# The heads of the first attention block, taken out of their loop and laid between weight tiles

### What does this kernel compute?

```python
def diff_attention(h, w_qkv, w_o, ..., subln_g, lam_init, cos, sin):
    qkv = h @ w_qkv                                   # 256x1024 @ 1024x3072
    q, k, v = jnp.split(qkv, 3, axis=-1)              # q, k: 8 heads x 2 x 64; v: 8 heads x 128
    q = jnp.concatenate([apply_rope(q[..., :A_ROT], cos, sin), q[..., A_ROT:]], axis=-1)   # A_ROT = 16
    k = jnp.concatenate([apply_rope(k[..., :A_ROT], cos, sin), k[..., A_ROT:]], axis=-1)
    q = q * (A_HEAD_DIM ** -0.5)                      # 0.125
    lam = ...
    def block(qi):
        s = jnp.einsum('bqhcd,bkhcd->bhcqk', qi, k).astype(jnp.float32)
        p = jax.nn.softmax(s, axis=-1)
        w = (p[:, :, 0] - lam * p[:, :, 1]).astype(v.dtype)
        return jnp.einsum('bhqk,bkhe->bqhe', w, v)
    ...
    o = rmsnorm(o, subln_g) * (1.0 - lam_init)        # per head, over its 128 values
    return o.reshape(B_, S, A_N_HEADS * 2 * A_HEAD_DIM) @ w_o
```

### Which lines change?

The loop over heads is removed. All three engines now run one loop over steps 0 to 27, a step for each weight tile (24 of QKV, the first 4 of WO), and tables say which piece of which head stands at which step: scores at steps 6, 8, ... 20, the exponentials a step later, the weighted difference two and its transposes three steps later. The first 16 tiles hold columns of queries and keys of the same two heads together, so each of their chunks is copied, rotated and transposed by itself. Products with V are made for two heads at a time in one PSUM bank, at steps 20, 23, 24 and 26; ScalarE squares and scales them, GpSimd works out the scales, and transposes and WO operand follow per pair of heads. The factor 0.125 goes into the copy of the queries, the maximum is negated by its own instruction. The folds of `ada` are spread anew over the same stretch, and two of its reductions use other banks.

```diff
-LOAD_BEFORE = {**FOLD_AFTER, **{a: 115 for a in range(80, 84)}, 34: 30, 35: 31, 36: 32, 37: 32, 38: 33}
-REDUCE_AFTER = {12: 2, 23: 3, 46: 5, 59: 6, 72: 7, 85: 8, 104: 9, 147: 11}
...
-QK_STEPS_A = (19, 20, 21, 22)
-QK_ORDER_A = (0, 4, 1, 5, 2, 6, 3, 7)
-
-HEADS_A = ((0, 4), (4, 7), (7, 8))
+LOAD_BEFORE = {**FOLD_AFTER, **{a: 115 for a in range(80, 84)}}
+REDUCE_AFTER = {11: 2, 23: 3, 46: 5, 59: 6, 72: 7, 85: 8, 104: 9, 147: 11}
+TAKE_AFTER = {16: 2, 28: 3, 55: 5, 68: 6, 81: 7, 94: 8, 111: 9, 156: 11}
+
+
+TURN_A = (3, 7, 11, 15)
+QK_A = {5: 0, 6: 1, 9: 2, 10: 3, 13: 4, 14: 5, 17: 6, 18: 7}
+SCORE_A = {6 + 2 * h: h for h in range(8)}
+EXP_A = {7 + 2 * h: h for h in range(8)}
+WEIGH_A = {8 + 2 * h: h for h in range(8)}
+WEIGHT_T_A = {9 + 2 * h: h for h in range(8)}
+GATE_DIAG_A, GATE_A = {13: 0, 16: 1}, {15: 0, 19: 1}
+PV_A = {20: 0, 23: 1, 24: 2, 26: 3}
+O_A = {23: 0, 25: 1, 27: 2}
+END_A, LAG_A = 28, 2
 
 CHUNKS_B = (2, 0, 1)
...
-            for m in range(8):
+            for m in range(16):
+                p, u = divmod(m, 4)
+                slot_free(m)
+                v = a_w_qkv[0].rearrange("(k p) n -> p k n", p=P)
+                for half in range(2):
+                    src = v[:, 2 * u:2 * u + 2, half * D + p * HC:half * D + (p + 1) * HC]
+                    sp.dma_start(raw[:, m % RAW, :, half * HC:(half + 1) * HC], src).then_inc(raw_in[m % RAW], 16)
+            for m in range(16, 24):
                 load_wide(m, a_w_qkv[0], m % 4, m // 4 * CH)
-            for turn in range(2):
-                for j in range(LOOP):
-                    load_wide(8 + j, a_w_qkv[0], j % 4, 2 * CH + j // 4 * CH, turn)
             for j in range(8):
                 load_tall(WO_A + j, a_w_o[0], j)
...
 
-            for first, end in HEADS_A:
-                pool.wait_ge(o_sq, end)
-                inv_sqrt(2 * first, 2 * (end - first), P).then_inc(qk_r, 1)
+            for p in range(4):
+                pool.wait_ge(pair_sq, p + 1)
+                f = stat[:, RSTD + 4 * p:RSTD + 4 * p + 4]
+                inv_sqrt(4 * p, 4, P).then_inc(pre_tmp, 1)
+                power[0] += 1
+                pool.wait_ge(pre_tmp, power[0])
+                nc.gpsimd.tensor_tensor(f.rearrange("p (h t) -> p h t", t=2), f.rearrange("p (h t) -> p h t", t=2),
+                                        stat[:, RDEN + 8 * p:RDEN + 8 * p + 8].rearrange("p (h c t) -> p h c t", c=2, t=2)[:, :, 0],
+                                        ALU.mult).then_inc(pair_f, 1)
...
+            def take_pair_chunk(p):
+
+                act.wait_ge(mm_done, QKV_A + 4 * (p + 1))
+                for t in range(T):
+                    c0 = p * CH
+                    nc.scalar.activation(proj[:, t, c0:c0 + HC], bank[2 * (p % 2) + t][:, 0:HC], ACT.Copy, scale=0.125)
+                    last = nc.scalar.activation(proj[:, t, c0 + HC:c0 + CH], bank[2 * (p % 2) + t][:, HC:CH], ACT.Copy)
+                last.then_inc(evac, 1)
+
+            def exp_a(h):
+                act.wait_ge(nmx_ok, h + 1)
+                for c in range(2):
+                    for t in range(T):
+                        n = 4 * h + 2 * c + t
+                        last = nc.scalar.activation(prob_a[:, h % 2, c, t], bank[4 + c][:, t * S:(t + 1) * S], ACT.Exp,
+                                                    bias=stat[:, NMX + n:NMX + n + 1], accum_out=stat[:, DEN + n:DEN + n + 1])
+                last.then_inc(exp_ok, 1)
+
+            def squares_a(p):
+                act.wait_ge(pair_pv, p + 1)
+                for h in (2 * p, 2 * p + 1):
+                    for t in range(T):
+                        c0 = h % 2 * S + t * P
+                        last = nc.scalar.activation(att[:, t, h * P:(h + 1) * P], bank[7][:, c0:c0 + P], ACT.Square,
+                                                    scale=stat[:, RDEN + 4 * h + t:RDEN + 4 * h + t + 1],
+                                                    accum_out=stat[:, SS + 2 * h + t:SS + 2 * h + t + 1])
+                last.then_inc(pair_sq, 1)
+
+            def scale_a(p):
+                act.wait_ge(pair_f, p + 1)
+                for h in (2 * p, 2 * p + 1):
+                    for t in range(T):
+                        c0 = h % 2 * S + t * P
+                        last = nc.scalar.activation(att[:, t, h * P:(h + 1) * P], bank[7][:, c0:c0 + P], ACT.Copy,
+                                                    scale=stat[:, RSTD + 2 * h + t:RSTD + 2 * h + t + 1])
+                last.then_inc(pair_o, 1)
+
+            def operand_a(p):
+                act.wait_ge(o_t, p + 1)
+                nc.scalar.activation(h_hi[:, 2 * p:2 * p + 2], bank[6][:].rearrange("p (k s) -> p k s", k=2), ACT.Copy,
+                                     scale=stat[:, MISC + 6:MISC + 7]).then_inc(o_hi, 1)
+
+            NH = 8
+            for m in range(LAG_A, END_A + LAG_A):
+                if m - 1 in PV_A:
+                    squares_a(PV_A[m - 1])
+                if m in EXP_A:
+                    exp_a(EXP_A[m])
+                split(QKV_A + SPL + m - LAG_A)
+                if m in TURN_A:
+                    take_pair_chunk(m // 4)
+                elif m % 4 == 3 and m < 24:
                     take_chunk(QKV_A, 0, m // 4, m // 4 % 2)
...
+                if m in QK_A:
+                    h = QK_A[m]
+                    act.wait_ge(qk_t, h + 1)
+                    nc.scalar.activation(qkT[:].rearrange("p (a h) s -> p a h s", a=2)[:, :, h],
+                                         bank[7][:].rearrange("p (a s) -> p a s", a=2), ACT.Copy).then_inc(qk_ev, 1)
+                if m in GATE_A:
+                    gate_half(0, GATE_A[m])
+                if m in WEIGHT_T_A:
+                    h = WEIGHT_T_A[m]
                     act.wait_ge(wgt_t, h + 1)
...
+                    nc.scalar.activation((wgtT, wgtT_late)[h // 4][:, h % 4], bank[6][:].rearrange("p (k s) -> p k s", k=2),
                                          ACT.Copy).then_inc(wgt_ev, 1)
...
+                if m - 1 in PV_A:
+                    scale_a(PV_A[m - 1])
+                if m in O_A:
+                    operand_a(O_A[m])
+            operand_a(3)
...
+            def rotate_pair(p):
+
+                v_.wait_ge(evac, p + 1)
+                q = proj[:, :, p * CH:(p + 1) * CH].rearrange("p t (h d) -> p t h d", d=64)[:, :, :, 0:16]
+                for h in range(2):
+                    last = ve.tensor_tensor(rope_t[:, :, :, 8 * h:8 * h + 8], q[:, :, :, 8 - 8 * h:16 - 8 * h],
+                                            rope_a_sb[:, :, 1, 8 * h:8 * h + 8].unsqueeze(2).to_broadcast([P, T, 8, 8]), ALU.mult)
+                link(last)
+                link(ve.tensor_tensor(q, q, rope_a_sb[:, :, 0].unsqueeze(2).to_broadcast([P, T, 8, 16]), ALU.mult))
+                ve.tensor_tensor(q, q, rope_t[:], ALU.add).then_inc(turn_a, 1)
+
+            def max_a(h):
+                v_.wait_ge(sc_ok, h + 1)
+                for c in range(2):
+                    n = NMX + 4 * h + 2 * c
+                    last = ve.tensor_reduce(stat[:, n:n + 2], bank[4 + c][:].rearrange("p (t s) -> p t s", t=2),
+                                            AX.X, ALU.max, negate=True)
+                last.then_inc(nmx_ok, 1)
+
...
+            def operand_a(p):
+                v_.wait_ge(o_hi, p + 1)
+                ve.scalar_tensor_tensor(out=h_lo[:, 2 * p:2 * p + 2], in0=bank[6][:].rearrange("p (k s) -> p k s", k=2),
+                                        scalar=stat[:, MISC + 6:MISC + 7], in1=h_hi[:, 2 * p:2 * p + 2].bitcast(F32), op0=ALU.mult,
+                                        op1=ALU.subtract).then_inc(o_lo, 1)
+
...
+            for m in range(LAG_A, END_A + LAG_A):
+                low(QKV_A + SPL + m - LAG_A)
+                if m in TURN_A:
+                    rotate_pair(m // 4)
+                if m in WEIGH_A:
+                    weigh_a(WEIGH_A[m])
+                if m in SCORE_A:
+                    max_a(SCORE_A[m])
+                if m in GATE_DIAG_A:
+                    gate(0, 16, GATE_DIAG_A[m])
+                if m in O_A:
+                    operand_a(O_A[m])
+            operand_a(3)
...
+            def qk_transposes_a(h):
+
+                pe.wait_ge(turn_a, h // 2 + 1)
+                if h:
+                    pe.wait_ge(qk_ev, h)
+                if h == 4:
+                    pe.wait_ge(ada_col, 3)
+                if h == 6:
+                    pe.wait_ge(gate_ok, 1)
+                for a in range(2):
                     for t in range(T):
...
+                        c0 = h // 2 * CH + a * HC + h % 2 * P
+                        last = nc.tensor.transpose(bank[7][:, a * S + t * P:a * S + (t + 1) * P], proj[:, t, c0:c0 + P], ident[:])
                 last.then_inc(qk_t, 1)
 
...
+            def scores_a(h):
+                pe.wait_ge(qk_ev, h + 1)
+                if h:
+                    pe.wait_ge(exp_ok, h)
+                for c in range(2):
+                    for t in range(T):
```

(217 more changed lines are left out.)

13 lines of the change are left out of this document (5 added, 8 removed).

### What does the profiler show before the change?

The page is one execution under the profiler, slowest core; times in us unless marked ns, Lnnn a source line. Parts: engine busy times, 40 slices in busy tenths (PEclk is TensorE's granted clock), DMA queues, the critical chain, the costliest instruction groups (busy, mean ns, idle before and its releaser), DMA issues.

```text
span 1111.2 us, 12943 instructions
## 1 busy us (share of the span) xinstructions
PE 1021.2 (92%) x4856; PEld 842.6 (76%) x4856; DVE 742.1 (67%) x1049; ACT 540.6 (49%) x869; POOL 50.7 (5%) x92
## 2 busy tenths in 40 slices
PE   3599879999999988799999998999998899999997
PEld 2488667888878776677888786888787678888786
DVE  6688877877865798677765445637454557777653
ACT  1354655544443456356444334665544456555441
POOL 2100010000000401000000001000000000000000
PEclk9999989999999999999999999999999899999999
DMA  8798414998877473437875454656533437655551
GB/s 326 226 388 323 138 58 129 344 323 284 293 263 258 147 239 121 152 114 250 287 223 178 161 189 130 206 173 197 157 116 99 133 109 232 189 172 179 181 189 38
DMA packets 124789, 219.84 MB, mean 198 GB/s; under 512 B 9107, under 2 KB 77960, under 8 KB 124728
## 3 DMA queue, kind: packets, MB, share of 16 engines
q1 hardware_dynamic: 123440, 216.05, 59.5%
q0 software_dynamic: 960, 2.86, 0.9%
q10 hardware_dynamic: 328, 0.12, 0.0%
HBM read 217.94 MB, written 1.05 MB: 197 GB/s over the span
## 4 chain that ended last, share of the span: by engine, by line
PE 83%; DVE 8%; ACT 4%; DMA 2%; issue 2%; POOL 0%; DVEq 0%; SPq 0%; POOLq 0%; ACTq 0%
PE bank L1604 15%; PE bank L1606 15%; PE bank L1605 15%; PE bank L1619 6%; PE bank L1621 6%; PE bank L1620 6%; PE bank L1649 2%; PE bank L1651 2%; PE bank L1650 2%; PE bank L1704 2%; DMA ada<-in_ada_w 2%; ACT w_hi L541 1%; DVE ada_acc L966 1%; PE bank L1636 1%; PE bank L1637 1%
## 5 line engine op out<-in xcount | busy, mean ns | idle before, releaser
L943 DVE TENSOR_TENSOR w_lo<-raw,w_hi 128x1024 fp32r<-128x1024 f32 x312 | 379.1, 1224 | 268.4 <-ACT w_hi L541 268.0
L541 ACT ACTIVATE w_hi<-raw 128x1024 fp32r<-128x1024 f32 x312 | 327.5, 1060 | 422.7 <-PE bank L1606 228.0
L1604 PE MATMUL bank<-w_hi,h_hi 128*128 128x512 f32 x768 | 306.1, 399 | 5.1 <-issue 4.9
L1606 PE MATMUL bank<-w_hi,h_lo 128*128 128x512 f32 x768 | 300.5, 391 | 0.0
L1605 PE MATMUL bank<-w_lo,h_hi 128*128 128x512 f32 x768 | 299.7, 390 | 0.0
L1604 PEld LDWEIGHTS bank<-w_hi,h_hi 128*128 128x128 f32 x768 | 144.8, 189 | 35.4 <-issue 6.4
L1606 PEld LDWEIGHTS bank<-w_hi,h_lo 128*128 128x128 f32 x768 | 144.5, 188 | 31.2
L1605 PEld LDWEIGHTS bank<-w_lo,h_hi 128*128 128x128 f32 x768 | 144.9, 189 | 29.1 <-issue 0.5
L966 DVE SCALAR_TENSOR_TENSOR ada_acc<-ada,cond,ada_acc 128x1024 f32<-128x1024 f32 x70 | 89.5, 1278 | 4.9 <-DMA ada<-in_ada_w 4.6
L1619 PE MATMUL bank<-w_hi,u_hi 128*128 128x512 f32 x216 | 86.2, 399 | 4.4 <-DVE act_u L1263 3.6
L1621 PE MATMUL bank<-w_hi,u_lo 128*128 128x512 f32 x216 | 84.9, 393 | 0.0
(11 more groups left out here) (265 smaller groups left out, 1198.3 us busy)
## 6 DMA issues: line engine op xcount, KB each, us to landing
ada<-in_ada_w SPq DMA_DIRECT2D x96, 512.0 KB, 5.5
raw<-in_f_w_in SPq DMA_DIRECT2D x176, 256.0 KB
raw<-in_w_in SPq DMA_DIRECT2D x46, 512.0 KB
raw<-in_f_w_out SPq DMA_DIRECT2D x44, 512.0 KB
raw<-in_w_up SPq DMA_DIRECT2D x88, 256.0 KB
raw<-in_a_w_qkv SPq DMA_DIRECT2D x24, 512.0 KB
raw<-in_w_down SPq DMA_DIRECT2D x22, 512.0 KB
raw<-in_b_w_qkv SPq DMA_DIRECT2D x12, 512.0 KB
```

The source lines that it names most:

```text
L541: nc.scalar.activation(w_hi[:, m % SPL], raw[:, m % RAW], ACT.Copy).then_inc(hi_done, 1)
L943: ve.tensor_tensor(w_lo[:, m % SPL], raw[:, m % RAW], w_hi[:, m % SPL].bitcast(F32), ALU.subtract).then_inc(lo_done, 1)
L1604: mm(o, hi, w_hi[:, s, k], start=(u == 0 and k == 0), stop=False)
L1606: last = mm(o, lo, w_hi[:, s, k], start=False, stop=(u == 3 and k == 1))
```

### What were the times without the change?

| | |
|---|---|
| time, median of 3 runs | 1112.64 us (1111.01 to 1112.64) |
| time of the profiled execution | 1112.96 us |
| its span in the profile | 1111.2 us |
| busy TensorE (PE) | 1021.2 us, 92% |
| busy VectorE (DVE) | 742.1 us, 67% |
| busy ScalarE (ACT) | 540.6 us, 49% |
| busy GpSimd (POOL) | 50.7 us, 5% |
| moved by DMA | 219.84 MB, mean 198 GB/s |
| chain that ended last | PE 83%, DVE 8%, ACT 4%, DMA 2%, issue 2% |

### What did the forecast say?

TensorE was taken to bound the kernel to the end of QKV, then the head chain through VectorE and ScalarE; 17 - 4 - 7 leaves 6 to 7 us gained, so 1105.5 us, range 1097 to 1112.

### Faster or slower?

The kernel now needs 2.3% more time.

The changed kernel takes 1140.07 us (median of 4 runs, 1138.85 to 1140.96) against 1112.64 us. The ratio is 1.0233, with a 95% interval of 1.0207 to 1.0259: slower by some 27 us, where 7 us of gain were forecast.

A forecast was written before the change was run, and what follows sets the result against it.

The forecast's parts named there:

- Some 25 us of TensorE work replace a stretch of 42 us: 17 us to gain.: Between last QKV and first WO product: 42 us removed, 25 us TensorE work added; 17 us gained if TensorE never waits.
- VectorE leads in steps 6 to 22, with 8.5 to 9 us for two steps against 7.5 us of TensorE; take off 4 us.: Weight steps 6 to 22: VectorE's two-step work, 8.5 to 9 us, exceeds TensorE's some 7.5 us; 4 us lost.
- Products with V in one bank wait for the pair before: at step 24 and after step 27, some 7 us more.: End of attention: products wait for squares, GpSimd and scaling of the pair before, chain some 7 us; about 7 us lost.
- What follows is bound by TensorE and moves with it.: After the changed stretch: TensorE bounds the rest, which moves forward with the gain of 6 to 7 us.
- At worst VectorE and the pairs' chain add up and each of steps 6 to 27 waits 0.9 us: 1115 us.: Steps 6 to 27: VectorE and pair chain add instead of overlapping, about 0.9 us per step, 1115 us; slower given 0.10.

### Why was the prediction wrong?

**The main cause.** The eight heads ran in a closed ring between ScalarE and VectorE that took 10.65 us a head, that is for two steps of one weight tile each. ScalarE put the exponentials of a head ahead of the rounding of a weight tile; VectorE put two weight tiles and two folds (each adds a slice of the modulation weights) ahead of the weighted difference and the next maximum. So each engine's turn waited for the other's. With only the order of these pieces exchanged, and the same work, the kernel went from 1140.07 to 1119.5 us, a head took 8.44 us, and TensorE was busy 60.66 of 61.80 us among the heads. A second loss lies at the end of the attention; with that end alone mended the kernel took 1125.79 us.

**"Some 25 us of TensorE work replace a stretch of 42 us: 17 us to gain."** This term holds in size. In the kernel before, TensorE's idle time (12.4 us) and missing clock (5.0 us: length times the part of the clock that was not granted) from the last QKV product to the feed-forward come to 17.4 us. The changed kernel had 43.8 us of the two in the same work. But the 25 us are not the sum of the busy times: TensorE was busy for 30.8 us of the 41.9 us up to the first WO product. The part that low clock has in the 17 us stood in no term of the forecast.

**"VectorE leads in steps 6 to 22, with 8.5 to 9 us for two steps against 7.5 us of TensorE; take off 4 us."** This is the step that failed. VectorE's own work was 7.1 us for a head, or some 8.5 us with the rotation, and it did not lead once the order was mended: TensorE did, at 8.44 us. The busy times of each engine were added up and compared, but the order in each queue was not followed through the semaphores: the exponentials of a head wait for its maximum, the maximum for the tile ahead of it in VectorE's queue, that tile for ScalarE's rounding, and that for the exponentials of the head before. In place of 4 us the ring cost 7 periods x 2.21 us = 15.5 us: the transposes of the last head's weights began at 152.87 us, with the order exchanged at 137.41 us. From there to the first WO product passed 10.4 us in place of 6.2, as TensorE, after a wait of 4.2 us for that head, ran at a clock of 0.50 from 152 to 162 us. Together that is 19.7 us, close to the 20 us that the new order gave back.

The Trainium skill, in "PSUM — Partial Sum Buffer", section "Engine vs sequencer instructions", states that the queues of ScalarE, VectorE and GpSimd are strict FIFO. The trace agrees: ScalarE's rounding starts at 82.47 us, just as the last exponential ahead of it ends (82.02 us and 0.48 us long), and VectorE, which waits for that rounding, is idle for 2.94 us.

**"Products with V in one bank wait for the pair before: at step 24 and after step 27, some 7 us more."** The place was right, but most of the waiting was of another kind, and there was more of it. TensorE idled 18.2 us after the last QKV product, from 148.6 to 194.2 us, with the last head's 4.2 us among them. Products with V waited only once for the scaling of the pair before, 1.1 us, and the chain of squares, GpSimd and scaling was shorter than the 7 us forecast: about 5 us for a pair (182.23 to 187.17 us). The other 12.9 us are four waits for VectorE's part of WO's operand (1.6, 3.2, 3.3 and 4.9 us). Three of them come from queue order: the operand of a pair stood behind the scaling of the next pair on ScalarE (3.2 and 3.3 us) and, for the last pair, behind two weight tiles and two folds on VectorE (4.9 us). The clock was 0.50 in 152 to 162, 176 to 178 and 190 to 198 us, each time in or behind one of the long waits. With products with V in two banks, their steps moved, and the last operand ahead of those tiles, the kernel took 1125.79 us, 14 us less, with the order of the heads as it was.

The Trainium skill, in "Perfetto Trace Analysis", section "Matmuls", advises to rotate independent groups of products through different PSUM banks, so that one is emptied while the next is made. The run with two banks agrees in direction, but it moved steps and the last operand as well, so no run here shows the banks alone; the wait of 1.1 us is all that the trace of the changed kernel puts down to the one bank.

**"What follows is bound by TensorE and moves with it."** This held within 2 to 3 us: the feed-forward began 25.6 us later, and the profiled execution ended 28.0 us later.

**"At worst VectorE and the pairs' chain add up and each of steps 6 to 27 waits 0.9 us: 1115 us."** The right kind of loss, too small. It comes to some 20 us of waiting, where the changed kernel had 30.2 us of idle time. The ring alone cost 2.21 us a head or 1.1 us a step, and the 13.6 us of missing clock stood in no case.

With the order of both engines exchanged and the end mended, the kernel took 1111.16 us, 0.3% less than before. So the gain that was forecast isn't there even then. By the sum of above that kernel still loses 14.9 us from 66.7 us to the feed-forward, 8.0 us of idle time and 6.9 us of missing clock, against the 17.4 us before. Of the idle time 5.6 us are waits for operands of WO (2.6, 1.6 and 1.4 us). From the first WO product to the feed-forward its clock is 0.90 and then 0.84, where the kernel before had 0.97.

### What carries over to other kernels?

When work is laid between the steps of a loop that several engines walk in order, write the queue of each engine for two steps one beside the other, and follow one item round until it comes back to the first engine. If that round is longer than each engine's own work (here 10.65 us against 8.44), it sets the period, though no engine is busy all the time. Two engines that each wait long for the other in the profile, with idle time on both, are a sign of it. In each step put first what another engine waits for, and last what has slack, as tiles that are needed only several steps later.

### What did the hardware show unexpectedly?

A pause of a few us on TensorE cost more than itself: in the changed kernel, after 190 to 194 us, in which TensorE was idle, the next products of WO ran at a granted clock of 0.50, half of full speed and so 1.2 GHz, until 199.5 us. One product then took 0.43 us of the chain in place of 0.23. Clock made up about a third of the loss ahead of the feed-forward (8.6 of 26.4 us). A pause does not always do it: behind the same wait of 1.56 us ahead of the first WO product the products followed at 0.23 us in the run with the order exchanged, and at 0.43 us for some 3 us in the run that mended the end as well. What made the difference stays open.

The listed clock can mislead. From 36 to 45 us, ahead of QKV, it is 0.50 in the profiled executions with both engines' order exchanged, with the mended end, and with both edits, and 1.00 in the kernel before, the changed one and the two runs with one engine's order. Yet in all seven traces the first QKV products follow one another at 0.43 us, up to between 47.7 and 49.5 us, and at 0.23 us from then on. So the products ran at the low clock there in all of them, and the clock does not set these runs apart in that stretch; why the column shows 1.00 in four stays open.
